# Moving expert rows among the mixing's additions, splitting the last gate store, and issuing three gate loads from another engine

### What is the reference?

```python
# x: 512 tokens x 2048, f32, one layer
y_mix = concat([rms_norm(y_attn), rms_norm(y_lru)])        # 512 x 2048
x = layer_norm(ALPHA * x + y_mix @ w_out)                  # the mixing
x = layer_norm(ALPHA * x + memory_cross_attention(x, mem)) # 4 heads, 256 memory tokens
# PEER: per token 8 heads x 16 experts out of 16384
s1, s2 = scores of q = x @ w_pq against two sets of 128 keys
idx, gate = softmax of the 16 best of v1 + v2               # per head
act = gelu(sum(peer_u[idx] * x)) * gate                     # 128 dots per token
x = layer_norm(ALPHA * x + sum(act * peer_v[idx]))          # 128 rows added per token
```

### Which lines change?

Three things change. In VectorE's sequence the blocks of rows among the mixing's additions become 2, 2, 4, 2, 4 and then 4 (they were 2, 2, 6, 2, 6 and then 2), so 74 rows stand ahead of the dense stage and 182 are spread over it; the buffer windows that are counted in rows shift with them, and ScalarE's gelu steps follow. The last of the eight gate stores is made as two pieces, the first of which holds the columns of gate group 0, and the load of group 0 no longer waits for the second piece. The loads of gate groups 2 to 4 are issued by ScalarE instead of SyncE, at dense positions 1, 2 and 4, behind the same semaphore.

```diff
-HALVES_BEFORE = 38
+HALVES_BEFORE = 37
...
-GELU_AT = [16 * k + 8 for k in range(4)]
+GELU_AT = [16 * k for k in range(1, 4)]
...
             def load_gates(q):                      # SyncE
-                if q >= 2:
-                    sp.wait_ge(g_ready, q - 1)
                 sp.dma_start(WD[q % 2]..., gates_d...).then_inc(wd_in[q % 2], 16)
...
             def store_gates(k):
                 sp.wait_ge(ws_ev, 8 * k + 8)
-                sp.dma_start(gates_d[k], WS).then_inc(gates_out, 16)
+                if k < DT // TG - 1:
+                    sp.dma_start(gates_d[k], WS).then_inc(gates_out, 16)
+                else:
+                    first = 8 * TG
+                    sp.dma_start(gates_d[k][:, 0:first], WS[:, 0:first]).then_inc(gates_first, 16)
+                    sp.dma_start(gates_d[k][:, first:], WS[:, first:]).then_inc(gates_out, 16)
...
                         if k == DT // TG - 1:
+                            sp.wait_ge(gates_first, 16)
+                            sp.wait_ge(gates_out, 16 * (DT // TG - 1))
+                            load_gates(0)
                             sp.wait_ge(gates_out, 16 * (DT // TG))
-                            load_gates(0)
                             load_gates(1)
-                if p == TILES[0] + 3:
-                    load_gates(2)
-                if p == TILES[0] + 4:
-                    load_gates(3)
-                if p == TILES[0] + 6:
-                    load_gates(4)
...
+            def load_gates(q):                      # ScalarE
+                act.wait_ge(g_ready, q - 1)
+                act.dma_start(WD[q % 2]..., gates_d...).then_inc(wd_in[q % 2], 16)
...
                 for _ in range(TILES[g]):
+                    if p in (1, 2, 4):
+                        load_gates({1: 2, 2: 3, 4: 4}[p])
                     rows_until(p)
...
             for k, b in enumerate((2, 3, 1)):       # VectorE
                 add_mix(b, 2, k, "mix231.2")
-            some_rows(6)
+            some_rows(4)
             for k, b in enumerate((2, 3, 1)):
                 add_mix(b, 3, 3 + k, "mix231.3")
             first_norm(2, "mix2.3")
             some_rows(2)
             for k, b in enumerate((3, 1)):
                 add_mix(b, 0, 6 + k, "mix31.0")
-            some_rows(6)
+            some_rows(4)
             for k, b in enumerate((3, 1)):
                 add_mix(b, 1, k, "mix31.1")
             first_norm(3, "mix3.1")
             first_norm(1, "mix1.1")
             best_keys(2, "b0.key2")
             best_pairs(0, 2)
-            some_rows(2)
+            some_rows(4)
```

More of the change, by code:

```diff
@@ L436, in build @@
         ws_ev, gates_out = sem("ws_ev"), sem("gates_out")
+        gates_first = sem("gates_first")
         wd_in = [sem(f"wd_in{e}") for e in range(2)]
@@ L1467, in _ @@
             gelu_rows()
-            gelu_rows()
             pq(0, 2)
@@ L1475, in _ @@
             did(evict(QTD, two_banks(6)), "d.q")
+            gelu_rows()
             gate_exps(2)
@@ L1570, in rows_until @@
                     gate_exps(12 + ROUTE_POS[p])
+            def load_gates(q):
+                act.wait_ge(g_ready, q - 1)
+                act.dma_start(WD[q % 2].rearrange("p (g n) -> p g n", g=DT // TG),
+                              gates_d[:, :, q * 8 * TG:(q + 1) * 8 * TG].rearrange("g p n -> p g n")
+                              ).then_inc(wd_in[q % 2], 16)
             p = 0
```

### What did one profiled run look like?

The page is one execution under the profiler, slowest core; times in us unless marked ns, Lnnn a source line. Parts: engine busy times, 40 slices in busy tenths (PEclk is TensorE's granted clock), DMA queues, the critical chain, the costliest instruction groups (busy, mean ns, idle before and its releaser), DMA issues.

```text
span 3186.5 us, 26888 instructions
## 1 busy us (share of the span) xinstructions
PE 3082.0 (97%) x10342; PEld 1885.6 (59%) x10342; DVE 2062.2 (65%) x3070; ACT 364.4 (11%) x650; POOL 696.4 (22%) x553
## 2 busy tenths in 40 slices
PE   8999999999996999999989999999999999999997
PEld 5444444444445478679873446885448884468743
DVE  5364633442777798999996766656566565555575
ACT  1223202311001211112210000000000000000000
POOL 0000000000331143422224343223222222222230
PEclk9999999999997999999999999999999999999998
DMA  7222221176896698999999999999999999999995
GB/s 276 73 79 72 82 66 60 37 265 237 317 411 278 259 387 353 422 394 370 380 359 384 399 392 421 421 418 417 418 421 421 418 419 416 422 421 421 418 406 217
DMA packets 151655, 1023.44 MB, mean 321 GB/s; under 512 B 16368, under 2 KB 21616, under 8 KB 35568
## 3 DMA queue, kind: packets, MB, share of 16 engines
q0 software_dynamic: 78800, 559.97, 42.9%
q1 hardware_dynamic: 72736, 461.86, 37.0%
HBM read 1000.79 MB, written 20.97 MB: 321 GB/s over the span
## 4 chain that ended last, share of the span: by engine, by line
DMA 39%; PE 36%; DVE 18%; issue 4%; POOL 1%; ACT 1%; DVEq 0%; SPq 0%; ACTq 0%
DMA arena<-peer_v,arena 37%; PE ps L726 11%; DVE arena L1909 6%; PE ps L1170 5%; PE ps L996 3%; PE ps L1143 3%; PE ps L894 2%; PE ps L920 2%; DVE arena L1950 2%; DVE arena L1898 2%; PE ps L797 1%; DVE arena L1947 1%; DVE arena L1836 1%; DMA arena<-peer_ut 1%; PE ps L690 1%
## 5 line engine op out<-in xcount | busy, mean ns | idle before, releaser
L1170 PE MATMUL ps<-arena 128*128 128x512 f32 x2048 | 884.1, 594 | 18.4 <-DVE arena L1961 14.2
L1143 PE MATMUL ps<-arena 128*128 128x256 f32 x4096 | 892.6, 379 | 2.4 <-DMA arena<-peer_ut 2.4
L1143 PEld LDWEIGHTS ps<-arena 128*128 128x128 f32 x4096 | 774.6, 190 | 110.5 <-DMA arena<-peer_ut 4.6
L1909 DVE SCALAR_TENSOR_TENSOR arena<-arena 128x2048 f32<-128x2048 f32 x256 | 602.9, 2355 | 296.3 <-DMA arena<-peer_v,arena 229.6
L1898 DVE CUSTOM_DVE_ANT_0 arena<-arena 128x2048 f32<-128x2048 f32 x256 | 587.0, 2294 | 276.6 <-DMA arena<-peer_u,arena 275.9
L1170 PEld LDWEIGHTS ps<-arena 128*128 128x128 f32 x2048 | 390.1, 191 | 510.1 <-issue 488.4
L638 POOL DMA_INDIRECT arena<-peer_u,arena x256 | 347.5, 1357 | 1060.9 <-DVE arena L1898 864.5
L653 POOL DMA_INDIRECT arena<-peer_v,arena x256 | 325.5, 1272 | 722.9 <-DVE arena L1909 682.4
L726 PE MATMUL ps<-arena 128*128 128x512 f32 x800 | 345.2, 592 | 1.1 <-ACT arena L1210 1.1
L726 PEld LDWEIGHTS ps<-arena 128*128 128x128 f32 x800 | 151.9, 190 | 192.2 <-issue 192.2
L1210 ACT ACTIVATE arena<-ps 128x512 f32<-128x512 f32 (+2 forms) x247 | 144.5, 612 | 763.6 <-PE ps L912 147.4
(11 more groups left out here) (183 smaller groups left out, 1847.9 us busy)
## 6 DMA issues: line engine op xcount, KB each, us to landing
arena<-peer_ut SPq DMA_DIRECT2D x128, 1024.0 KB, 9.2
arena<-peer_vt SPq DMA_DIRECT2D x128, 1024.0 KB, 9.1
arena<-w_row SPq DMA_DIRECT2D x52, 1024.0 KB, 8.3
arena<-w_mix SPq DMA_DIRECT2D x40, 1024.0 KB, 4.9
arena<-w_once SPq DMA_DIRECT2D x74, 512.0 KB, 3.5
arena<-w_feat SPq DMA_DIRECT2D x20, 1024.0 KB, 10.0
dense_gates<-arena SPq DMA_DIRECT2D x8, 2048.0 KB, 8.6
arena<-dense_gates POOLq DMA_DIRECT2D x11, 1024.0 KB, 24.5
```

The costliest lines, as they stand in the source:

```text
L1143: last = pe.matmul(ps[:, (e // 2) % 4, (e % 2) * DT:(e % 2 + 1) * DT], w[:, kt * P:(kt + 1) * P], XTD[:, kt * DT:(kt + 1) * DT], start=(kt ...
L1170: last = pe.matmul(bank(4 + (c % 2) * 2 + tb), G[:, t * DT + tb * P:t * DT + (tb + 1) * P], w[:, i * 512:(i + 1) * 512], start=(t == 0), s ...
L1909: dve.scalar_tensor_tensor(out=acc, in0=VB[e], scalar=AV[r // 4 % 2][:, r % 4:r % 4 + 1], in1=acc, op0=ALU.mult, op1=ALU.add).then_inc(v_f ...
```

### What were the times without the change?

| what | value |
|---|---|
| time, median of 3 runs | 3189.92 us (3187.04 to 3194.26) |
| profiled execution, its span | 3188.36 us, 3186.5 us |
| granted TensorE clock, mean share of full | 0.989 |
| busy: TensorE matmul, VectorE, GpSimd, ScalarE | 97%, 65%, 22%, 11% |
| 870 to 1000 us: TensorE busy, DMA busy share | 101.41 of 130 us, 0.95 |
| 1430 to 1665 us: VectorE busy | 225.27 of 235 us |
| 1669 to 2350 us: DMA busy share, GB/s | 0.99, 409 |
| 2350 to 3030 us: DMA busy share, GB/s | 1.01, 420 |

### What did the forecast say?

It took VectorE's late mixing addition to hold TensorE, and the gather-paced dense path, which TensorE met together, to set the end after the change. Terms -25 + 16.6 - 7, about -15 us, gave 3175 us, range 3162 to 3188.

### Did it help?

The kernel now needs 0.67% more time.

The kernel became slower: 3211.11 us (median of 4, 3209.78 to 3213.39) against 3189.03 us, ratio 1.0067, 95% interval 1.005 to 1.0085. The forecast was 3175 us. The profiled execution took 3213.39 us, its span 3211.3 us, 24.8 us more than the span before.

A forecast was written before the change was run, and what follows sets the result against it.

The forecast's parts named there:

- the two rows moved into the dense stage: In the gather-paced dense stage, two more rows ahead of the last gate multiplication, at 8.3 us each, cost 16.6 us.
- the lead should last: From the dense score maxima until the dense stage, VectorE's work is unchanged, so both engines stay some 25 us earlier.
- the forecast's lead: At the dense score maxima, TensorE and VectorE are both some 25 us earlier, after 4 us charged for two returned rows.
- TensorE's 28.6 us of waiting at the mixing: At the mixing, taking about 32 us off VectorE's path removes nearly all of TensorE's 22.68 and 5.92 us waits.
- The 4 us charged: Two rows return ahead of the dense score maxima, where VectorE had 2.08 us to spare; they cost 4 us.
- Gate loads by ScalarE: Issuing gate loads from ScalarE shortens VectorE's one wait of 11.7 us for them; credited with 7 us.
- The split store: Splitting the gate store gains nothing, because the first multiplication starts straight behind VectorE's other work.
- The strongest way to the other side: Rows ahead of the maxima cost 15.9 us, gate loads give nothing, dense rows cost 16.6: 4 us slower, 3194 us.
- the chance of 0.06 for slower: For the whole kernel: slower 0.06, beside faster 0.80 and within 0.2% 0.14.

### Why was the prediction wrong?

**The main cause.** The change made the kernel 22.1 us slower (3211.11 against 3189.03 us, ratio 1.0067) because VectorE stood two rows further back at each of ScalarE's gelu steps. Such a step is one instruction for four rows, and it waited up to 36 us for their dot products; what stood behind it in ScalarE's order, evictions that TensorE needed and a load of gates, waited with it. So the lead won at the mixing was lost, and the price of the two rows moved into the dense stage stayed (14.6 us with the rows moved alone); the late load of gates made up most of the rest. With the same change and only ScalarE's order altered, five gelu steps behind the evictions and two gate loads ahead of the gelu steps, the kernel took 3175.01 us against 3197.84 us for the kernel before beside it, ratio 0.994 (0.9921 to 0.9958), which is faster than before. The two ratios are 0.0127 apart, about 40 us.

**"From then until the dense stage VectorE does the same work as before, and the lead should last": this step failed.** VectorE's work was indeed the same, but the prediction followed TensorE and VectorE only and never asked what ScalarE waits for. At 1018 us TensorE was 24.9 us ahead of its old times, the forecast's lead. A gelu step that waited 12.53 us with an eviction behind it made TensorE wait 11.71 us, and the lead fell to 15.7 us (the same group of matmuls at 1134.05 instead of 1149.71 us). Another, which waited 26.16 us with an eviction behind it, made TensorE wait 18.12 us at 1304 us, and the lead was gone: that step got its dot products at 1303.12 us, hardly later than before (1301.82 us), so there was nothing for TensorE to gain by being early. With the rows moved alone the first V tile came at 1665.86 us; with five gelu steps behind the evictions it came at 1639.83 us, and the time fell by 28.2 us, from 3202.55 to 3174.36 us. The five were moved together, so their single shares are not known.

**TensorE's 28.6 us of waiting at the mixing, forecast to go nearly whole: right.** TensorE waited 22.68 and 5.92 us there before, and both waits were gone after. The lead behind them was even 33.2 us (965.34 instead of 998.56 us): the transposes between them had taken 8.2 us, at a granted clock of 0.50 from 983 to 997 us (the lower of its two levels, 1.2 and 2.4 GHz, after the wait of 22.68 us), and now took 4.09 us, at 1.00. The 4 us charged for the two rows put ahead of the dense score maxima were too few: the four rows there took 28.1 us (985.62 to 1013.76), since the last two waited for gathers, and TensorE waited 8.26 us for the probabilities. That the lead was then 24.9 us (1018.68 instead of 1043.62 us), as the forecast's 25, is luck: both terms were over 4 us too small, one a gain and one a cost.

**The two rows moved into the dense stage, forecast at 16.6 us: right in kind and near in size.** The moved rows alone cost 14.6 us; with the gathers of two dense rows left out, and VectorE's work on them kept, the cost was gone (ratio 0.9999, 0.999 to 1.0009). Of the 14.7 us between these two kernels, 10.7 us are there at the start of the last group of V tiles, and 2.6 us more come from that group's matmuls, which ran slower behind TensorE's wait. The 10.7 us are near an estimate from the rows' bytes: 4 gathers of 1.05 MB at the 420 GB/s that DMA moved from 2350 to 3030 us are 10.0 us. The forecast took a row's whole period, 8.3 us, which also holds the tile loads that go on beside the gathers; it came near the whole cost partly by luck, since it had no term for the slower matmuls. The Trainium skill, in "DMA: Bandwidth & Descriptors", section "Bandwidth", lists 425 GB/s for a 16 MB transfer; the trace's 420 GB/s agrees, and by the page the estimate would be 9.9 us.

**Gate loads by ScalarE, credited with 7 us for a shorter wait of VectorE: wrong, alone and together.** With only the loads and the split store changed, VectorE's wait of 11.7 us for gates was gone, yet the time did not change by anything that can be measured (ratio 0.9993, 0.9983 to 1.0003). TensorE began its second group of V tiles at 1731.36 instead of 1734.44 us after a wait of 7.04 us, ran it at first at a granted clock of 0.85 (1731 to 1751 us; before, 1.00 from 1734 to 1754), and was 0.2 us ahead when it ended (1954.03 instead of 1954.27 us). Together with the moved rows the load of gate group 4 stood behind a gelu step that waited 36.18 us, went out at 1713.32 instead of 1690.81 us, and VectorE's wait for gates rose from 11.7 to 18.1 us instead of falling. With the loads of groups 3 and 4 ahead of the gelu steps the excess over the kernel before fell from 22.1 to 11.4 us, so their place was worth about 10 us. The same page of the Trainium skill, section "Issuing engines are not separate DMA queues", says that issuing from several engines only saves the time of issuing; the time of the run with the loads alone agrees, though its trace shows one thing more: the load of group 3 no longer stood behind a V tile's load on SyncE and went out by 1668.63 instead of at 1677.07 us. The split store, forecast to gain nothing, was not run by itself.

**The strongest way to the other side** was given in the prediction as 4 us slower, by dearer rows and gate loads that give nothing. It named none of ScalarE's waits, so the chance of 0.06 for slower was priced without the path that decided.

**The sum, with the order mended.** The moved rows with the gelu steps behind the evictions brought a lead of 27.8 us to the first V tile (1667.67 - 1639.83), gave back 10.9 us of it by the last gate multiplication (3030.11 to 3013.18 us is 16.9 us), and ended 13.6 us faster. So the lead of some 25 us does last when ScalarE does not take it. That 13.6 us is near the forecast 15 us is partly luck: without the 7 us for gate loads, which this kernel does not have, the forecast's terms give -25 + 16.6, 8.4 us, and the lead was larger and the two dense rows cheaper than forecast. The whole change with ScalarE's order altered was faster by its ratio of 0.994, which is 19 us (13 to 25 by the interval), and 15 us lie within that.

### What carries over to other kernels?

When instructions move on one engine, go through every other engine's order and ask which of its steps now waits for something later, and what stands behind that step: an in-order engine passes its longest wait on to evictions and DMA issues that have nothing to do with it. Where a helper does its work in steps of four and rows move in twos, the phase of the steps decides, so an edit that costs nothing alone (the gate loads) can cost 10 us beside another (the moved rows). Where DMA is busy all the time, an estimate of moved work from its bytes over the measured rate is a fair start for the delay at the point that waits (10.0 us against 10.7 us here); what the wait then costs in slower matmuls comes on top.

### What did the runs show of the hardware that was not expected?

A wait costs TensorE a little after its end as well. TensorE's windows in the kernel with the moved rows alone (gate store and loads as before), after its wait of 6.91 us at the last multiplication (stretch, then PE, PEld, DVE, ACT and POOL busy, granted clock, DMA share, GB/s):

```profile
3040.00:3060.00 20.00, 20.00 (x41) 8.65 (x42) 15.99 (x11) 0.21 (x1) 12.63 (x8) 0.87 0.97 394
3060.00:3180.00 120.00, 120.00 (x280) 52.82 (x278) 75.30 (x88) 0.41 (x2) 21.41 (x16) 1.00 0.78 313
```

The granted clock was 0.87 of full over the 20 us behind the wait, so for part of them at the lower of its two levels (1.2 and 2.4 GHz), and 1.00 after; in the kernel before, with a wait of 0.95 us, it was 1.00 from 3030 to 3050 us. The same 320 matmuls took 140.22 instead of 137.60 us, 2.6 us that come on top of the wait itself.

A gate load of 1 MB took 27.3 us to land in the kernel after (the median of the three by ScalarE between 1660 and 1760 us), while the V tiles of 1 MB beside it took 9.3 us. The gate loads on ScalarE's queue moved 3.15 MB in 3120 packets, about 1 KB each. The median hides a spread: one by one the three took 5.3, 27.3 and 30.4 us, and in the kernel before, where SyncE issued them, 5.6, 26.9 and 23.2 us. So ScalarE's queue is not what makes them slow, and neither are the small packets alone: the quick one went out while DMA had little to do (share 0.37 from 1665 to 1677 us), the next while it was nearly full (0.97 from 1677 to 1705 us). Why gate loads take three times as long as V tiles then was not tried.
